# Six high-part buffers, and low parts written over the raw expert slabs

## The chip, the cores and the metric

The kernel runs on one core of a Trainium2 chip. The metric is the device time of one execution in microseconds (us). The core's engines are TensorE (PE, matmuls; PEld is its weight load), VectorE (DVE), ScalarE (ACT), GpSimd (POOL) and SyncE (SP, which here only issues DMAs). Each has its own instruction queue and works through it in order; they meet through semaphores.

## What is computed

A two-layer encoder trunk on 512 + 256 tokens of width 1024, all in float32. Layer 0 has a dilated window attention and a latent attention, layer 1 a neighbourhood attention; the change touches neither. Each layer ends in a mixture of experts in which every expert chooses its tokens (here 64 of the 512 and 32 of the 256, 96 rows per expert, 16 experts):

```python
def expert_choice_ffn(h, router, w_gate, w_up, w_down):
    ...
    aff = jax.nn.softmax((xt @ router).astype(jnp.float32), axis=-1)
    gate, idx = lax.top_k(aff.T, cap)
    xe = xt[idx]
    hid = jax.nn.silu(jnp.einsum('ecd,edf->ecf', xe, w_gate)) * jnp.einsum('ecd,edf->ecf', xe, w_up)
    ye = jnp.einsum('ecf,efd->ecd', hid, w_down) * gate[..., None].astype(h.dtype)
    out = jnp.zeros_like(xt).at[idx.reshape(-1)].add(ye.reshape(-1, D))
```

Each of w_gate, w_up and w_down is 1024 x 1024 per expert.

## The kernel before

**Stages.** The program is a list of stages, among them out0, ffn0, route0, moe0 and mix1 for layer 0, and out1, ffn1, route1, moe1 and final for layer 1. Behind every stage stands a barrier: each engine drains its work, adds one to the semaphore `ended`, and waits until all five have done so (end_phase, L247 to L249).

- ffn: ScalarE scales the normed rows, SP stores them to DRAM and then issues the loads of the first twelve weight slabs (sp_first, L1500), TensorE transposes the rows and computes the router's logits, VectorE evacuates the transposes times the gain (L336).
- route: VectorE runs softmax and top-k in a chain of small steps (L1397 to L1424), ScalarE one exponential, TensorE a few transposes. Beside that, ScalarE splits slabs 0 to 2 (act_split_early, L1530), GpSimd makes their low parts (pool_split_early, L1533), and SP loads three more slabs into the raw slots that come free (sp_early, L1524).
- moe: the experts.

**Exact products from split operands.** A float32 operand is split into a high part and a low part (the rest). A product is three passes: x_hi by w_hi, x_lo by w_hi, x_hi by w_lo. A weight slab is 256 rows of one matrix, 128 x 2 x 1024 in SBUF, 1 MB. An expert takes twelve slabs, four each for gate, up and down. For each slab:

1. SP loads it into one of twelve raw slots (load, L1490). Before that it waits until the low part of the slab twelve back has been made.
2. ScalarE copies it into one of three w_hi buffers (split_hi, L1537). Before that it waits until TensorE has used the slab three back (`used`).
3. VectorE writes raw minus high into one of three w_lo buffers (split_lo, L1544).
4. TensorE runs twelve matmuls of 512 columns (product, L1551 to L1563) and adds one to `used`.

**Order in the expert stage.** TensorE does gate and up of expert e, turns the gathered rows of e+1, does down of e-1, turns hid of e. ScalarE's program for an expert (act_step, L1634) is the high parts of its twelve slabs in order, with y of the expert before last and h_hi behind the third of them (index 2), silu behind the seventh, and x_hi of the next expert behind the last. VectorE's (dve_step, L1693) is the low parts in order, h_lo behind the fourth (index 3; behind index 2 in the run of the last down product), then x and hid behind the eleventh, and x_lo at the end. The first expert has only gate and up, eight slabs; the last down product stands alone at the end.

In the rows, `proj_ps` holds gate products, `score_ps` up products, `pT_ps` down products, and `o_ps` the transposes. `arena` is a large SBUF tensor of which the raw slots are a part, so a split reads `arena`.

**Memory.** w_hi lies over the tile x, x_hi to h_lo over hT, and w_lo over aT. All of them are free in the expert stage.

## Time and profile before

| | us |
|---|---|
| median of 3 runs (lowest, highest) | 2584.22 (2580.78, 2592.97) |
| the profiled execution | 2582.14 |
| its span, first to last instruction | 2580.1 |
| TensorE busy | 2296.9 (89%) |
| VectorE busy | 1420.5 (55%) |
| ScalarE busy | 1288.0 (50%) |
| GpSimd busy | 319.5 (12%) |
| routing starts, layer 0 and layer 1 | 767.70, 1939.38 |

The span is the time that the trace covers; the execution's own time is 2.0 us longer. The mean granted clock of TensorE is 0.93 of full speed. The two expert stages, from the first expert matmul at 803 to about 1373 and from 1975 to about 2544, are nearly half of the span.

A row of a timeline is: start, duration, engine, line, operation, output<-input, shape, count, and in brackets the idle time of the engine before it with what released it. "PEq L248" means the queue of that engine at the barrier.

### The profile page before, as it was taken

How to read it: one execution, taken by the hardware profiler on the slowest of the kernel's cores; microseconds unless marked ns; L12 is line 12 of the kernel's file. 1: busy time of each engine (PE TensorE's matmuls, PEld its weight loads, DVE VectorE, ACT ScalarE, POOL GpSimd, SP SyncE). 2: the span in 40 equal slices, each digit the busy share in tenths (PEclk: the TensorE clock that was granted, in tenths of full speed). 3: DMA queues.
4: the chain of work that ended last, by engine and by line, in shares of the span. 5: the costliest groups of instructions: out<-in, count | busy, mean ns of one | idle time of the engine just before them, and what ended most of it. 6: DMA issues, size and time to landing. Idle time of an engine off the chain costs nothing. (4 is left out here: it accounts for less than half of the span.)

```text
span 2580.1 us, 32739 instructions
## 1 busy us (share of the span) xinstructions
PE 2296.9 (89%) x11472; PEld 1732.4 (67%) x11472; DVE 1420.5 (55%) x1984; ACT 1288.0 (50%) x1591; POOL 319.5 (12%) x198
## 2 busy tenths in 40 slices
PE   6999997999884999999993799999894999999993
PEld 3777864676773777777772788888683677777772
DVE  2212123343426888888883332232525898898883
ACT  2312213344323777777774243342423777777774
POOL 0000000000002122221111122131002122112210
PEclk9999997999976999999996899999886999999997
DMA  4110111000065999999973211010046899999983
GB/s 174 30 56 14 53 59 76 20 10 11 9 269 175 360 387 386 385 388 393 386 264 101 91 60 39 22 61 1 1 176 253 321 388 388 392 386 385 387 328 118
DMA packets 138375, 503.32 MB, mean 195 GB/s; under 512 B 14807, under 2 KB 23383, under 8 KB 136004
## 3 DMA queue, kind: packets, MB, share of 16 engines
q1 hardware_dynamic: 131140, 477.26, 48.5%
q0 software_dynamic: 7168, 25.17, 4.2%
q8 instruction: 42, 0.69, 0.1%
q14 instruction: 25, 0.20, 0.0%
HBM read 471.59 MB, written 32.31 MB: 195 GB/s over the span
## 5 line engine op out<-in xcount | busy, mean ns | idle before, releaser
L1547 DVE TENSOR_TENSOR w_lo<-arena,w_hi 128x2048 fp32r<-128x2048 f32 x378 | 860.3, 2289 | 151.1 <-ACT w_hi L1542 147.8
L1542 ACT ACTIVATE w_hi<-arena 128x2048 fp32r<-128x2048 f32 x384 | 735.5, 1917 | 287.3 <-PE pT_ps L1561 110.6
L576 ACT ACTIVATE arena<-proj_ps 128x384 f32<-128x384 f32 (+3 forms) x78 | 37.9, 486 | 369.1 <-PE proj_ps L552 244.4
L400 PE MATMUL score_ps<-arena 128*128 128x256 f32 (+6 forms) x576 | 176.1, 429 | 30.6 <-ACT arena L503 11.2
L1561 PE MATMUL proj_ps<-w_hi,x_hi 128*96 128x512 f32 x512 | 164.6, 403 | 11.0 <-DVE x_lo L1679 6.2
L1561 PE MATMUL pT_ps<-w_hi,h_hi 128*96 128x512 f32 x512 | 163.3, 400 | 9.2 <-DVE h_lo L1683 9.2
L495 ACT ACTIVATE arena<-pT_ps 128x512 f32<-128x512 f32 (+3 forms) x172 | 90.7, 527 | 159.6 <-PE pT_ps L411 159.0
L423 PE MATMUL o_ps<-arena 128*128 128x64 f32 (+1 forms) x1360 | 159.2, 260 | 7.3 <-ACT arena L495 3.6
L1561 PE MATMUL proj_ps<-w_hi,x_lo 128*96 128x512 f32 x512 | 161.6, 397 | 0.0
L1561 PE MATMUL proj_ps<-w_lo,x_hi 128*96 128x512 f32 x512 | 161.5, 396 | 0.0
L1561 PE MATMUL pT_ps<-w_hi,h_lo 128*96 128x512 f32 x512 | 161.3, 396 | 0.0
L1561 PE MATMUL pT_ps<-w_lo,h_hi 128*96 128x512 f32 x512 | 160.7, 395 | 0.0
L1561 PE MATMUL score_ps<-w_hi,x_hi 128*96 128x512 f32 x512 | 159.7, 393 | 0.4 <-DVE w_lo L1547 0.4
L1561 PE MATMUL score_ps<-w_hi,x_lo 128*96 128x512 f32 x512 | 159.7, 393 | 0.0
L1561 PE MATMUL score_ps<-w_lo,x_hi 128*96 128x512 f32 x512 | 159.7, 393 | 0.0
L423 PEld LDWEIGHTS o_ps<-arena 128*128 128x128 f32 (+1 forms) x1360 | 146.9, 178 | 18.7 <-issue 7.6
L578 DVE COPY arena<-proj_ps 128x384 f32<-128x384 f32 (+5 forms) x38 | 20.5, 539 | 233.5 <-PE proj_ps L552 162.4
L1737 POOL COPY moe_scatter_idx<-idxT 96x1 uint32 (+1 forms) x32 | 36.6, 1145 | 849.1 <-ACT arena L1632 849.1
L1547 POOL TENSOR_TENSOR w_lo<-arena,w_hi 128x2048 fp32r<-128x2048 f32 x6 | 26.9, 4508 | 922.6 <-ACT w_hi L1542 922.6
L400 PEld LDWEIGHTS score_ps<-arena 128*128 128x128 f32 (+1 forms) x576 | 90.9, 199 | 56.5 <-issue 24.5
L503 ACT ACTIVATE arena<-arena,nmax 128x256 f32<-128x256 f32 (+5 forms) x216 | 98.4, 456 | 59.8 <-DVE nmax L454 58.7
L310 PE MATMUL proj_ps<-ident,arena 128*128 128x128 f32 x192 | 43.1, 391 | 79.7 <-ACT arena L293 57.7
(177 smaller groups left out, 4076.1 us busy)
## 6 DMA issues: line engine op xcount, KB each, us to landing
arena<-w_gate SPq DMA_DIRECT2D x128, 1024.0 KB, 8.1
arena<-w_up SPq DMA_DIRECT2D x128, 1024.0 KB, 9.5
arena<-w_down SPq DMA_DIRECT2D x128, 1024.0 KB, 8.4
arena<-w_c SPq DMA_DIRECT2D x12, 1024.0 KB, 4.8
arena<-w_out SPq DMA_DIRECT2D x2, 4096.0 KB, 12.5
arena<-w_a SPq DMA_DIRECT2D x2, 3072.0 KB, 13.3
residual_rows<-x SPq DMA_DIRECT2D x12, 512.0 KB, 2.6
normed_rows<-arena SPq DMA_DIRECT2D x12, 512.0 KB, 3.4
```

What stands on the lines that cost most here:

```text
L310: last = pe.transpose(proj_ps[:, half, c * P:(c + 1) * P], self.xn[:, t, k * P:(k + 1) * P], ident[:])
L400: last = pe.matmul(score_ps[:u.nq, j % 2, u.cols(i)], q(u, h), k(u, h), start=True, stop=True)
L423: last = pe.matmul(o_ps[:u.nq, 0, i * HD:(i + 1) * HD], self.pT[:u.kt, b, at:at + u.nq], v(u, h, t), start=(m == 0), stop=(m == len(u.tile ...
L495: act.activation(self.pT[:u.kt, b, :w], pT_ps[:u.kt, b, :w], ACT.Copy).then_inc(self.pT_in, 1)
L503: last = act.activation(self.probs[:u.nq, b, u.cols(i)], src[:u.nq, b, u.cols(i)], ACT.Exp, scale=-1.0 if self.bias else 1.0, bias=nmax[:u ...
L576: return eng.activation(dst, src(bank), ACT.Copy, scale=1.0 if scale is None else scale)
L578: return eng.tensor_copy(dst, src(bank))
L1542: act.activation(w_hi[:, self.part_slot(run, i)], self.raw[:, slot], ACT.Copy).then_inc(self.w_hi, 1)
L1547: dve.tensor_tensor(w_lo[:, slot], self.raw[:, self.raw_slot(run, i)], w_hi[:, slot].bitcast(F32), ALU.subtract).then_inc(self.w_lo, 1)
L1561: last = pe.matmul(bank[:CAP, half], a[:, c], w[:, slot, j, half * 512:(half + 1) * 512], start=(c == 0 and n == 0), stop=(c == DC - 1 and ...
L1737: pool.tensor_copy(self.scatter_idx[:CAP, :], idxT[:CAP, bass.ds(e, 1)]).then_inc(self.relisted, 1)
```

## The change

- There are six high-part buffers in place of three: w_hi (three, over x) and w_hi_more (three, over aT, where w_lo was).
- A slab's low part is written over its raw slab. There is no w_lo buffer any more; `w_lo[i]` is raw slot i.
- A load into a raw slot waits for `used` of the slab twelve back, in place of its low part.
- SP's three loads during routing (sp_early) are gone. They are now the first ones of the expert stage.
- ScalarE's early high parts are six in place of three. They move from behind the exponential in route to the end of ffn, behind a wait for the stored rows.
- GpSimd's early low parts are six in place of three, and move from route to ffn.

```diff
-PARTS = 3
+PARTS = 6
...
-            w_hi = part("w_hi", PARTS, SL, FF)
+            w_hi = [part("w_hi", PARTS // 2, SL, FF)]
...
-            w_lo = part("w_lo", PARTS, SL, FF)
+            w_hi.append(part("w_hi_more", PARTS // 2, SL, FF))
+            w_lo = [part(f"w_lo{i}", SL, FF) for i in range(RAW)]
...
+            def hi(self, run, i):
+                half, slot = divmod(self.part_slot(run, i), PARTS // 2)
+                return w_hi[half][:, slot]
+
+            def lo(self, run, i):
+
+                return w_lo[self.raw_slot(run, i)][:]
+
             def load(self, sp, run, e, i, first=False):
...
-                    sp.wait_ge(self.w_lo, after(self.number(run, e, i) - RAW))
+                    sp.wait_ge(self.used, after(self.number(run, e, i) - RAW))
...
-                    for i in range(NS + PARTS, 3 * NS):
+                    for i in range(NS, 3 * NS):
                         self.load(sp, "step", e0 + 1, i)
...
-            def sp_early(self, l):
-                def f(sp):
-                    for i in range(NS, NS + PARTS):
-                        self.load(sp, "step", NE * l + 1, i)
+            def act_split_early(self, l):
+                def f(act):
+
+                    act.wait_ge(rows_stored, 16 * 2 * NT * (l + 1))
+                    for i in range(PARTS):
+                        self.split_hi(act, "first", NE * l, i)
                 return f
...
-                act.wait_ge(self.used, after(n - PARTS))
-                act.activation(w_hi[:, self.part_slot(run, i)], self.raw[:, slot], ACT.Copy).then_inc(self.w_hi, 1)
+                if run != "first" or e or i >= PARTS:
+                    act.wait_ge(self.used, after(n - PARTS))
+                act.activation(self.hi(run, i), self.raw[:, slot], ACT.Copy).then_inc(self.w_hi, 1)
...
-                dve.tensor_tensor(w_lo[:, slot], self.raw[:, self.raw_slot(run, i)], w_hi[:, slot].bitcast(F32),
+                dve.wait_ge(self.w_hi, after(self.number(run, e, i)))
+                dve.tensor_tensor(self.lo(run, i), self.raw[:, self.raw_slot(run, i)], self.hi(run, i).bitcast(F32),
...
-                      "out0": [outs[0].act, norms["ffn0"].act_squares], "ffn0": [norms["ffn0"].act], "route0": [routes[0].act, experts.act_split_early(0)], "moe0": [experts.act(0)],
+                      "out0": [outs[0].act, norms["ffn0"].act_squares], "ffn0": [norms["ffn0"].act, experts.act_split_early(0)], "route0": [routes[0].act], "moe0": [experts.act(0)],
...
-            run(pool, {"route0": [experts.pool_split_early(0)], "route1": [experts.pool_split_early(1)], "moe0": [experts.pool(0)], "mix1": [mix_c.pool_early], "c": [mix_c.pool], "moe1": [experts.pool(1)]})
+            run(pool, {"ffn0": [experts.pool_split_early(0)], "ffn1": [experts.pool_split_early(1)], "moe0": [experts.pool(0)], "mix1": [mix_c.pool_early], "c": [mix_c.pool], "moe1": [experts.pool(1)]})
```

The same edit stands for ffn1 and route1. What it moves on ScalarE, from the scaling of the rows (L293 before, L294 after) to the first expert; `route_exped` is the wait of routing's exponential. Before:

```order
L293 ACTIVATE arena<-x,rstd 128x1024 x5
L1384 ACT_TABLE_LOAD [waits route_exped]
L1384 ACTIVATE arena<-arena 128x96 [waits ended]
L1542 ACTIVATE w_hi<-arena 128x2048 [waits moe_used,moe_w_in0]
L1542 ACTIVATE w_hi<-arena 128x2048 [waits moe_used,moe_w_in1]
L1542 ACTIVATE w_hi<-arena 128x2048 [waits moe_used,moe_w_in2]
L1615 ACTIVATE x_hi<-arena 128x768 [waits moe_x_in,ended]
```

ScalarE at the same place in the changed kernel:

```order
L294 ACTIVATE arena<-x,rstd 128x1024 x5
L1551 ACTIVATE w_hi<-arena 128x2048 [waits moe_w_in0,rows_stored]
L1551 ACTIVATE w_hi<-arena 128x2048 [waits moe_w_in1]
L1551 ACTIVATE w_hi<-arena 128x2048 [waits moe_w_in2]
L1551 ACTIVATE w_hi_more<-arena 128x2048 [waits moe_w_in3]
L1551 ACTIVATE w_hi_more<-arena 128x2048 [waits moe_w_in4]
L1551 ACTIVATE w_hi_more<-arena 128x2048 [waits moe_w_in5]
L1385 ACT_TABLE_LOAD [waits route_exped]
L1385 ACTIVATE arena<-arena 128x96 [waits ended]
L1623 ACTIVATE x_hi<-arena 128x768 [waits moe_x_in,ended]
```

The splits have moved ahead of the exponential and of the barrier that it waits for, and are six. GpSimd, from the program's start to the first gather of layer 0, before:

```order
L1866 UNCONDITIONAL_BRANCH [waits barrier_Pool_Activation_PE_DVE_SP_gather]
L1547 ISA [waits ended]
L1547 TENSOR_TENSOR w_lo<-arena,w_hi 128x2048 [waits moe_w_hi_made,ended]
L1547 TENSOR_TENSOR w_lo<-arena,w_hi 128x2048 [waits moe_w_hi_made] x2
L1729 COPY moe_gather_idx<-idxT 96x1 [waits moe_x_turned,ended]
L1732 DMA arena<-normed_rows,moe_gather_idx 96x1024 [waits moe_listed]
```

GpSimd at the same place in the changed kernel:

```order
L1874 UNCONDITIONAL_BRANCH [waits barrier_Pool_Activation_PE_DVE_SP_gather]
L1555 ISA [waits ended]
L1555 TENSOR_TENSOR w_lo<-arena,w_hi 128x2048 [waits moe_w_hi_made,ended]
L1555 TENSOR_TENSOR w_lo<-arena,w_hi 128x2048 [waits moe_w_hi_made] x2
L1555 TENSOR_TENSOR w_lo<-arena,w_hi_more 128x2048 [waits moe_w_hi_made] x3
L1737 COPY moe_gather_idx<-idxT 96x1 [waits ended,moe_x_turned]
L1740 DMA arena<-normed_rows,moe_gather_idx 96x1024 [waits moe_listed]
```

Three more splits stand between the first ones and the gather. The `ended` for which the first split waits is that of the stage before ffn now, and was that of ffn before.

## Rows read from the trace of the kernel before

**Rows 1.** Chain of work in time order, layer 1: start us, us, what.

```profile
2111.47 11.09 PE proj_ps L1561 x48
...
2146.05 11.09 PE proj_ps L1561 x48
...
2530.25 13.37 PE pT_ps L1561 x48
```

**Rows 2.** Busy us (instructions) per engine in one expert's stretch, clock, DMA share, GB/s.

```profile
2081.00:2115.00 34.00, 34.00 (x159) 24.09 (x158) 30.77 (x17) 25.61 (x17) 6.70 (x4) 1.00 1.03 390
```

**Rows 3.** Timeline of VectorE, first instruction of routing in each layer.

```profile
767.70 0.48 DVE L1397 MEMSET arena<- 48x512 f32 x1 [6.15 <-PEq L248]
...
1939.38 0.48 DVE L1397 MEMSET arena<- 48x512 f32 x1 [7.10 <-SPq L248]
```

**Rows 4.** Timeline of TensorE, the last logits of ffn0.

```profile
760.62 6.85 PE L1369 MATMUL pT_ps<-router_sb,hT 128*128 128x16 f32 x32
```

**Rows 5.** Timeline of GpSimd in route0, and its first work behind it.

```profile
772.53 13.45 POOL L1547 TENSOR_TENSOR w_lo<-arena,w_hi 128x2048 fp32r<-128x2048 f32 x3 [772.08 <-ACT w_hi L1542]
793.42 0.18 POOL L1729 COPY moe_gather_idx<-idxT 96x1 uint32<-96x1 uint32 x1 [7.45 <-DVEq L248]
```

**Rows 6.** GpSimd splits by tile and line: ns min/median/max, first and last start us.

```profile
L1547 POOL TENSOR_TENSOR w_lo<-arena,w_hi x6: 4494/4504/4527, 772.5 to 1953.1; 128x2048 fp32r<-128x2048 f32 x6
...
L1171 POOL TENSOR_TENSOR c_v_lo<-arena,c_v_hi x4: 4495/4514/4520, 1406.2 to 1686.4; 128x2048 fp32r<-128x2048 f32 x4
```

**Rows 7.** Timeline of SP, the issue of the first four slab loads in each layer.

```profile
742.15 4.15 SPq L1497 DMA_DIRECT2D arena<-w_gate  x4
...
1919.16 3.67 SPq L1497 DMA_DIRECT2D arena<-w_gate  x4
```

**Rows 8.** DMA issues of 742:743, 1919.1:1920, 749:750.5: count, size, us to landing.

```profile
arena<-w_gate SPq DMA_DIRECT2D x1, 1024.0 KB, 7.9
...
arena<-w_gate SPq DMA_DIRECT2D x1, 1024.0 KB, 6.8
...
arena<-w_up SPq DMA_DIRECT2D x2, 1024.0 KB, 18.3
```

**Rows 9.** Timeline of VectorE in mix1.

```profile
1406.68 4.62 DVE L334 TENSOR_TENSOR n_lo<-arena,n_hi 128x256 fp32r<-128x256 f32 x2 [1.05 <-ACT n_hi L356]
```

**Rows 10.** VectorE's evacuation of the transposes in mix0 and ffn, all of them.

```profile
L336 DVE TENSOR_TENSOR hT<-proj_ps,gcol x36: 678/691/692, 22.1 to 1931.6; 128x512 f32<-128x512 f32 x36
```

**Rows 11.** Timeline of TensorE, its data waits at the first expert of layer 1.

```profile
1996.40 0.70 PE L1561 MATMUL score_ps<-w_hi,x_hi 128*96 128x512 f32 x2 [0.21 <-DVE w_lo L1547]
...
2006.20 1.17 PE L1561 MATMUL proj_ps<-w_hi,x_hi 128*96 128x512 f32 x2 [2.27 <-DVE w_lo L1547]
```

**Rows 12.** The page's groups: busy us, mean ns | idle before, its releaser.

```profile
L1561 PE MATMUL pT_ps<-w_hi,h_hi 128*96 128x512 f32 x512 | 163.3, 400 | 9.2 <-DVE h_lo L1683 9.2
```

**Rows 13.** Timeline of ScalarE ahead of the last down product.

```profile
2525.09 1.91 ACT L1542 ACTIVATE w_hi<-arena 128x2048 fp32r<-128x2048 f32 x1 [0.85 <-PE pT_ps L1561]
2526.91 1.09 ACT L1632 ACTIVATE arena<-pT_ps,gateT 96x1024 f32<-96x1024 f32 x1
2527.90 0.79 ACT L1619 ACTIVATE h_hi<-o_ps 128x768 fp32r<-128x768 f32 x1
```

**Rows 14.** Timeline of VectorE at the same place.

```profile
2527.03 2.29 DVE L1547 TENSOR_TENSOR w_lo<-arena,w_hi 128x2048 fp32r<-128x2048 f32 x1 [0.47 <-ACT w_hi L1542]
2529.24 0.95 DVE L1683 TENSOR_TENSOR h_lo<-o_ps,h_hi 128x768 fp32r<-128x768 f32 x1
```

**Rows 15.** DMA issues of 2052:2087 and 2433:2468, the up slabs.

```profile
arena<-w_up SPq DMA_DIRECT2D x4, 1024.0 KB, 10.9
...
arena<-w_up SPq DMA_DIRECT2D x5, 1024.0 KB, 9.1
```

**Rows 16.** As rows 2: routing of layer 0, and a stretch ahead of the last product.

```profile
768.00:793.00 25.00, 1.80 (x8) 0.83 (x8) 20.18 (x54) 6.96 (x5) 13.45 (x3) 0.50 0.72 265
...
2527.70:2528.70 1.00, 0.00 (x0) 0.00 (x0) 1.00 (x1) 0.99 (x2) 0.64 (x1) 0.59 0.00 0
```

More of the change, by code:

```diff
@@ L1517, in f @@
                         slot = self.raw_slot("step", s)
-                        sp.wait_ge(self.w_lo, after(self.number("step", e1, s) - RAW))
+                        sp.wait_ge(self.used, after(self.number("step", e1, s) - RAW))
                         sp.dma_start(self.raw[:, slot], w_down[l, NE - 1, s * SL * P:(s + 1) * SL * P, :].rearrange("(c p) n -> p c n", p=P)
@@ L1521, in sp @@
                 return f
-            def sp_early(self, l):
-                def f(sp):
-                    for i in range(NS, NS + PARTS):
-                        self.load(sp, "step", NE * l + 1, i)
-                return f
-            def act_split_early(self, l):
-                return lambda act: [self.split_hi(act, "first", NE * l, i) for i in range(PARTS)]
+            def act_split_early(self, l):
[3 more added lines that the diff above has]
+                        self.split_hi(act, "first", NE * l, i)
+                return f
             def pool_split_early(self, l):
@@ L1540, in split_hi @@
                 act.wait_ge(self.w_in[slot], 16 * uses)
-                act.wait_ge(self.used, after(n - PARTS))
-                act.activation(w_hi[:, self.part_slot(run, i)], self.raw[:, slot], ACT.Copy).then_inc(self.w_hi, 1)
+                if run != "first" or e or i >= PARTS:
+                    act.wait_ge(self.used, after(n - PARTS))
+                act.activation(self.hi(run, i), self.raw[:, slot], ACT.Copy).then_inc(self.w_hi, 1)
             def split_lo(self, dve, run, e, i):
-                n, slot = self.number(run, e, i), self.part_slot(run, i)
-                dve.wait_ge(self.w_hi, after(n))
-                dve.tensor_tensor(w_lo[:, slot], self.raw[:, self.raw_slot(run, i)], w_hi[:, slot].bitcast(F32),
+                dve.wait_ge(self.w_hi, after(self.number(run, e, i)))
+                dve.tensor_tensor(self.lo(run, i), self.raw[:, self.raw_slot(run, i)], self.hi(run, i).bitcast(F32),
                                   ALU.subtract).then_inc(self.w_lo, 1)
@@ L1554, in product @@
                     pe.wait_ge(self.w_lo, after(self.number(run, e, i)))
-                    slot = self.part_slot(run, i)
+                    hi, lo = self.hi(run, i), self.lo(run, i)
                     for j in range(SL):
                         c = (i - i0) * SL + j
-                        passes = [(a_hi, w_hi), (a_lo, w_hi), (a_hi, w_lo)]
+                        passes = [(a_hi, hi), (a_lo, hi), (a_hi, lo)]
                         for n, (a, w) in enumerate(passes):
                             for half in range(2):
-                                last = pe.matmul(bank[:CAP, half], a[:, c], w[:, slot, j, half * 512:(half + 1) * 512],
+                                last = pe.matmul(bank[:CAP, half], a[:, c], w[:, j, half * 512:(half + 1) * 512],
                                                  start=(c == 0 and n == 0), stop=(c == DC - 1 and n == 2))
@@ L1828, in _ @@
             run(sp, {"mix0": [load_x], "a": [mix_a.sp, a_stores_landed], "join": [mix_a.join_sp, mix_b.sp_early], "b": [outs[0].sp, mix_b.sp],
-                     "out0": [store_x(0)], "ffn0": [store_rows(0)], "route0": [experts.sp_early(0)], "moe0": [experts.sp(0)],
+                     "out0": [store_x(0)], "ffn0": [store_rows(0)], "moe0": [experts.sp(0)],
                      "mix1": [reload_x(0, "mix1"), mix_c.sp_first, mix_c.sp_early], "c": [outs[1].sp, mix_c.sp],
-                     "out1": [store_x(1)], "ffn1": [store_rows(1)], "route1": [experts.sp_early(1)], "moe1": [experts.sp(1)],
+                     "out1": [store_x(1)], "ffn1": [store_rows(1)], "moe1": [experts.sp(1)],
                      "final": [reload_x(1, "final"),
```

4 lines of the change are left out of this document (2 added, 2 removed).

## The prediction

> **What bounds the kernel now.** I read the chain of work in order of time first, then the busy time of one stretch of an expert stage, then each stage boundary by itself.
>
> Inside an expert stage the chain is TensorE alone. A product of 48 matmuls takes 11.1 us, and the gate product comes again after 2146.05 - 2111.47 = 34.6 us, which is one expert [rows 1]. In the stretch 2081:2115 TensorE is busy 34.00 of 34.00 us at the full granted clock, ScalarE 25.6 and VectorE 30.8 [rows 2]. These two split the weight slabs and wait for TensorE to free a buffer. So more buffers between them and TensorE have nothing to remove in the steady part. What can move lies in three places, each passed twice, once per layer: the stage with the norm and the logits (ffn) and the barrier behind it, the first expert, and the last expert.
>
> **The barrier ahead of routing.** Every stage ends with a barrier of all five engines (end_phase). In layer 0 VectorE starts routing at 767.70, released by TensorE; in layer 1 at 1939.38, released by SP, whose last work there is the issue of the twelve slab loads [rows 3]. TensorE's logits end at 760.62 + 6.85 = 767.47, so the barrier itself costs 0.23 us [rows 4]. GpSimd does nothing in ffn today. Its three low-part splits run inside routing, from 772.53 for 13.45 us, and then it waits 7.45 us more for VectorE: they are hidden [rows 5].
>
> The change moves the GpSimd splits from route to ffn, and makes them six. They then stand ahead of the ffn barrier, and routing can't begin before the last is done. For layer 0:
> - The first high part needs slab 0, issued at 742.15 [rows 7] and landed 7.9 us later, at 750.05 [rows 8]. It also waits for all row stores; the last of them is issued just ahead of that load and is half its size, so I take it as landed by then.
> - ScalarE's split takes 1.9 us [rows 13], the hand-over to GpSimd an estimated 0.1 us. GpSimd starts at about 752.1.
> - One GpSimd split of this size takes 4.49 to 4.53 us in the ten places of these rows [rows 6], and three in a row took 13.45 us. Six take 26.9 us: the last ends at 779.0. The later slabs don't hold it up. A load issued around 750 lands within 18.3 us [rows 8], at 768, and GpSimd comes to the sixth slab at 774.5.
> - With the barrier's 0.2 us routing starts at 779.2 in place of 767.7: **+11.5 us**.
>
> Layer 1: slab 0 issued at 1919.16, landed 6.8 us later at 1925.96 [rows 7, 8], GpSimd from 1928.0 to 1954.9, routing at 1955.2 in place of 1939.4: **+15.8 us**. Together +27.3 us. Behind the barrier stand TensorE, VectorE and the gathers, and nothing between routing's start and the first expert matmul gets shorter, since that is top-k, gather and transposes, not splits. The granted clock is 0.50 there already [rows 16], the lower of TensorE's two levels, so I let the longer wait cost no clock.
>
> Does GpSimd keep its 4.5 us beside VectorE's work of ffn? What the rows show of the two together: two small VectorE subtractions with both inputs in SBUF took 4.62 us where a GpSimd split, the first of L1171 at 1406.2, had just begun [rows 6, 9]; an instruction of twice their size takes 0.69 us [rows 10], and no split of that row took over 4.52 us. The one that came second stood still. VectorE's ffn work, L336, is that instruction of 0.69 us; it reads proj_ps and gcol, so one input is in PSUM. No row shows that form beside a GpSimd split. If it contends and comes first, GpSimd waits at most 0.69 us for each of the 5 and 2 that are left after its start, 5 us in all. If it comes second, VectorE waits, and TensorE's logits with it, under the cover of the GpSimd chain. I take nothing, as the top-k with its single input in SBUF leaves three splits at 13.45 us, and keep 5 us for the upper end. The Trainium skill (SBUF — State Buffer, "Who interferes with whom") has a rule for this: a VectorE instruction with two SBUF inputs contends with a GpSimd one that reads SBUF, and one with at most a single SBUF input doesn't. By that rule the term is nothing; a rule that let every overlap contend would give the 5 us.
>
> **The first expert.** Slabs 3 to 5 are ready when TensorE starts, in place of being split behind it. What that saves is what TensorE waits for today: 0.21 us ahead of slab 7. The longer gap, 2.27 us ahead of the second expert's first slab (slab 8), stays [rows 11]: its high part stands behind x_hi of the second expert in ScalarE's program, its low part behind that, with six buffers as with three. Gain 0.2 us a layer: **-0.4 us**.
>
> **The last expert.** Here the number of buffers is on the path. TensorE waits 9.2 us for h_lo in the two layers, 4.6 us each time [rows 12]. ScalarE's high part of slab 2 starts at 2525.09, when TensorE has freed a buffer; behind it in program order stand y at 2526.91 and h_hi at 2527.90 [rows 13]. VectorE's low part of that slab, 2527.03 to 2529.32, stands ahead of h_lo [rows 14]. With six buffers both parts can be made three slabs, 8.3 us, earlier. Then y starts at 2525.1, h_hi ends at 2525.1 + 0.99 + 0.79 = 2526.9, h_lo takes 0.95, and TensorE goes on at 2527.9 in place of 2530.25: 2.3 us a layer, **-4.6 us**. The cover for the earlier low parts is VectorE's time from about 2515, when hid can be done, to 2526.9: 12 us for four splits of 2.29 us. If it doesn't hold, the 4.6 us are lost.
>
> After this gap the last product takes 13.37 us where 11.1 is usual [rows 1], since the clock has fallen: 2.3 us. The mean clock of 2527.7 to 2528.7 is 0.59 [rows 16], so it fell at about 2527.9, just when TensorE would now go on. The shorter gap recovers between nothing and 2.3 us a layer. I take nothing, as the fall comes no later than the restart by these rows, and keep 4.6 us for the lower end.
>
> **Loads.** A raw slab is now free when TensorE has used it, not when its low part is made, and the three loads issued during routing (sp_early) move behind TensorE's first slabs. The lead of a load over its use is then 11 slabs of 2.77 us (11.1 / 4), 30.5 us. The slower loads, those of the up slabs, land within 10.9 us of their issue early in the layer and 9.1 us late in it [rows 15], so the queue isn't building up, and 15 us or more are left when the two splits (1.9 + 2.3 us) are taken off. Cost nothing; those 15 us are the cover.
>
> **Sum.** 27.3 - 0.4 - 4.6 = +22.3 us. The profiled execution took 2582.14 us, 2580.1 of them the span: 2604.4 us. It is 2.1 us under the median of the three runs, on which the sum gives 2606.5. I say 2605.
>
> **Rivals.**
> - The clock holds across the shorter gap in one layer or both: 2602 or 2600. For it: the fall came within 0.2 us of the new restart. Against: the restart can slip as easily. 0.15.
> - The splits don't get ahead, since ScalarE and VectorE go in order and stand at silu, y and hid, and the gain at the end is lost; or VectorE holds GpSimd up in ffn. Either gives 2609. Against both: the 12 us and the top-k above. 0.13.
> - Not slower: the low parts don't hold the barrier. That needs all six by 767.5 in layer 0, 15.4 us or 2.6 us each, and by 1939.1 in layer 1, 11.1 us or 1.85 each. VectorE takes 2.29 us for the same work, GpSimd never under 4.49. Only the gains would stand then: 2577. 0.05.
> - The loads come late, since twelve slabs are held in place of fifteen. It decides once a load takes more than about 26 us to land, against 10.9 now. If TensorE waited one landing of 10 us in each layer: 2625. 0.03.
>
> My forecast has 0.62, and 0.02 is for what I don't see. **Range:** 2598, both clocks held and 2 us for the scatter of the runs, to 2613, both costs of the second rival on the sum (2604.4 + 4.6 + 5, less 1). A measurement of this kernel tells 0.5% from no change, here 13 us. Slower by more than that: 0.89. Within it: 0.09, the third rival and a barrier cost of half my size. Faster by more needs gains that no wait of TensorE holds: 0.02.
>
> **What would show it.** Right: VectorE's first memset of routing follows a wait released by GpSimd, at about 779 in layer 0, and six GpSimd splits of 4.5 us stand without gaps before it; an expert keeps 34.6 us; TensorE's wait for h_lo is about 2.3 us. Wrong: splits under 3 us, or a barrier released by another engine; an expert longer than 34.6 us with TensorE waiting for w_lo; a longer stretch from routing's start to the first expert matmul.

## The result, and the profile after

The changed kernel takes 2604.85 us (median of 5 runs, 2602.91 to 2607.26). Timed in turn with it, the kernel before takes 2591.30 us (5 runs, 2580.78 to 2592.97). The ratio is 1.0065, with a 95% interval of [1.0042, 1.0088]: slower by 0.65%. (The quotient of the two medians alone is 1.0052; the ratio lies at that of the means, 2605.2 and 2588.4.) The two profiled executions lie further apart than these medians: 2582.14 and 2602.91 us, spans 2580.1 and 2600.9, a difference of 20.8 us. Why 20.8 in the one and 13.5 in the other is a question of its own, which experiment 9 takes up.

First the stages, from the first instructions of the timelines. "Gate" is the first gate matmul of an expert, "ffn" its first VectorE instruction, "routing" VectorE's first memset.

| us | before | after | difference |
|---|---|---|---|
| start to ffn, layer 0 | 733.39 | 733.60 | +0.2 |
| ffn to routing, layer 0 | 34.31 | 45.90 | **+11.6** |
| routing to first gate | 35.78 | 35.71 | -0.1 |
| first gate to second gate | 31.51 | 30.46 | -1.1 |
| second gate to last down product | 524.23 | 521.78 | -2.5 |
| last down product to ffn, layer 1 | 551.16 | 550.19 | -1.0 |
| ffn to routing, layer 1 | 29.00 | 45.24 | **+16.2** |
| routing to first gate | 35.65 | 35.70 | +0.1 |
| first gate to second gate | 31.17 | 30.93 | -0.2 |
| second gate to last down product | 524.05 | 522.07 | -2.0 |
| last down product to its last scaling (y) | 13.39 | 12.94 | -0.5 |

Two lines carry the loss, and both end at the barrier ahead of routing. The timeline of VectorE in the changed kernel, the first instruction of routing in each layer (it answers to [rows 3]):

```profile
779.50 0.48 DVE L1398 MEMSET arena<- 48x512 f32 x1 [17.75 <-POOLq L249]
...
1962.88 0.48 DVE L1398 MEMSET arena<- 48x512 f32 x1 [17.08 <-POOLq L249]
```

TensorE and SP are named as releasers before, the queue of GpSimd (POOLq) is now, and the wait is 17 us in place of 6 or 7. The name alone isn't proof (experiment 2 has a row where it misleads); the end of GpSimd's work is. The timeline of GpSimd, both layers (it answers to [rows 5, 6]):

```profile
752.40 13.51 POOL L1555 TENSOR_TENSOR w_lo<-arena,w_hi 128x2048 fp32r<-128x2048 f32 x3 [751.95 <-ACT w_hi L1551]
765.88 13.40 POOL L1555 TENSOR_TENSOR w_lo<-arena,w_hi_more 128x2048 fp32r<-128x2048 f32 x3
...
1935.78 13.51 POOL L1555 TENSOR_TENSOR w_lo<-arena,w_hi 128x2048 fp32r<-128x2048 f32 x3 [134.88 <-ACT w_hi L1551]
1949.25 13.40 POOL L1555 TENSOR_TENSOR w_lo<-arena,w_hi_more 128x2048 fp32r<-128x2048 f32 x3
```

Six splits of 4.5 us stand without a gap: 765.88 + 13.40 = 779.28, and routing starts 0.22 us later. In layer 1 they end at 1962.65, and routing starts 0.23 us later. VectorE's ffn work doesn't disturb them, nor they it. Two of its rows while GpSimd splits:

```profile
755.20 0.69 DVE L337 TENSOR_TENSOR hT<-proj_ps,gcol 128x512 f32<-128x512 f32 x1 [3.47 <-PE proj_ps L311]
756.05 0.69 DVE L337 TENSOR_TENSOR hT<-proj_ps,gcol 128x512 f32<-128x512 f32 x1 [0.16 <-PE proj_ps L311]
```

They take 0.69 us, as in [rows 10]. The steady part hasn't moved. The chain of work in time order, layer 1 (it answers to [rows 1]):

```profile
2100.57 11.08 PE proj_ps L1569 x48
...
2135.14 11.08 PE proj_ps L1569 x48
...
2551.58 12.91 PE pT_ps L1569 x48
```

An expert is 2135.14 - 2100.57 = 34.57 us, as before. TensorE's waits at the first and the last expert, timeline of layer 1 (to set beside [rows 11, 12]):

```profile
2029.51 1.17 PE L1569 MATMUL proj_ps<-w_hi,x_hi 128*96 128x512 f32 x2 [2.81 <-DVE w_lo L1555]
...
2551.58 0.86 PE L1569 MATMUL pT_ps<-w_hi,h_hi 128*96 128x512 f32 x2 [2.22 <-DVE h_lo L1691]
```

The wait for h_lo has halved, 4.59 to 2.22 us. The wait of 0.21 us ahead of slab 7 is gone. The wait for the second expert's first slab is still there. Why the wait for h_lo halved is seen in the timeline of ScalarE, ahead of the last down product (it answers to [rows 13]):

```profile
2548.73 1.11 ACT L1640 ACTIVATE arena<-pT_ps,gateT 96x1024 f32<-96x1024 f32 x1 [6.33 <-PE pT_ps L1569]
2549.74 0.80 ACT L1627 ACTIVATE h_hi<-o_ps 128x768 fp32r<-128x768 f32 x1
2550.43 1.90 ACT L1551 ACTIVATE w_hi_more<-arena 128x2048 fp32r<-128x2048 f32 x1
```

ScalarE now stands ready 6.33 us before y; before, a split of 1.9 us stood between TensorE's last matmul and y. What is left of the wait is y, h_hi and h_lo one behind the other.

### The profile page after: what moved, and what is told of

Its sections match the earlier page's. It is cut to its first block and busy times, and to the rows that moved or that the text cites. A ratio compares the mean times of both kernels' runs of the same rounds, so it can differ in the third digit from the quotient of the medians.

```text
span 2600.9 us, 32756 instructions
## 1 busy us (share of the span) xinstructions
PE 2300.1 (88%) x11472; PEld 1737.0 (67%) x11472; DVE 1394.5 (54%) x1978; ACT 1262.2 (49%) x1591; POOL 341.8 (13%) x204
## 5 line engine op out<-in xcount | busy, mean ns | idle before, releaser
L1555 DVE TENSOR_TENSOR w_lo<-arena,w_hi_more 128x2048 fp32r<-128x2048 f32 x186 | 417.5, 2285 | 120.1 <-ACT w_hi_more L1551 120.1
L1555 DVE TENSOR_TENSOR w_lo<-arena,w_hi 128x2048 fp32r<-128x2048 f32 x186 | 419.4, 2282 | 28.4 <-ACT w_hi L1551 28.4
L1551 ACT ACTIVATE w_hi<-arena 128x2048 fp32r<-128x2048 f32 x192 | 356.3, 1904 | 29.9 <-PE proj_ps L1569 11.3
L1551 ACT ACTIVATE w_hi_more<-arena 128x2048 fp32r<-128x2048 f32 x192 | 356.5, 1903 | 5.4 <-DMA arena<-w_up 2.6
L1569 PE MATMUL score_ps<-w_hi,x_lo 128*96 128x512 f32 x376 | 117.3, 393 | 0.0
L1745 POOL COPY moe_scatter_idx<-idxT 96x1 uint32 (+1 forms) x32 | 5.7, 178 | 848.2 <-ACT arena L1640 848.2
L1569 PE MATMUL score_ps<-w_hi,x_hi 128*96 128x512 f32 x376 | 117.2, 392 | 0.0
L1569 PE MATMUL proj_ps<-w_hi_more,x_lo 128*96 128x512 f32 x368 | 114.9, 393 | 0.0
L1569 PE MATMUL proj_ps<-w_hi_more,x_hi 128*96 128x512 f32 x368 | 114.6, 392 | 0.0
```

The source lines that it names most:

```text
L1551: act.activation(self.hi(run, i), self.raw[:, slot], ACT.Copy).then_inc(self.w_hi, 1)
L1555: dve.tensor_tensor(self.lo(run, i), self.raw[:, self.raw_slot(run, i)], self.hi(run, i).bitcast(F32), ALU.subtract).then_inc(self.w_lo, 1)
L1569: last = pe.matmul(bank[:CAP, half], a[:, c], w[:, j, half * 512:(half + 1) * 512], start=(c == 0 and n == 0), stop=(c == DC - 1 and n == 2))
L1745: pool.tensor_copy(self.scatter_idx[:CAP, :], idxT[:CAP, bass.ds(e, 1)]).then_inc(self.relisted, 1)
```

## Experiments

In all of them the splits, the precision and the outputs are those of the kernel, and no work is left out. A span is that of one profiled execution, to be set against 2580.1 (before) and 2600.9 (after). A ratio is to the kernel before, timed in turn with the run, with its 95% interval; where none is given there was a single execution.

**1. Where the early low parts stand.** The changed kernel with GpSimd's six splits back in routing:

```diff
-            run(pool, {"ffn0": [experts.pool_split_early(0)], "ffn1": [experts.pool_split_early(1)],
+            run(pool, {"route0": [experts.pool_split_early(0)], "route1": [experts.pool_split_early(1)],
```

> The changed kernel, but GpSimd makes its six early low parts in the route stage, as the kernel before made its three; the high parts stay in ffn. My theory, that the cost is the barrier held by GpSimd: routing starts at about 767.9 in layer 0 again (779.5 in the changed kernel), six splits of 4.48 us end 26.9 us later, at 795.0, and hold the route barrier 1.6 us longer than the top-k does, so the span is 2600.9 - 28.0 + 3.2 = 2576 us. Rival, that the cost comes from writing low parts over raw slabs or from loads with three slabs less lead: the expert stages are what costs, the barrier's place changes little, and the span stays above 2595 us.

Measured: 2588.76 us (12 runs), ratio 0.9996 [0.9982, 1.0009], span 2584.6. The stage ffn to routing is back at 34.30 us in layer 0: the barrier's cost is gone. The span is 8.6 us above the 2576 of the forecast, mainly for two reasons. The ffn of layer 1 took 34.31 us in place of 29.00 (experiment 9), and routing to the first gate took 38.4 and 38.2 us in place of 35.7, of which the forecast had 1.6 us a layer. The latter is in the timeline of VectorE, layer 0:

```profile
769.14 1.09 DVE L1406 TENSOR_TENSOR arena<-arena 128x96 f32<-128x96 f32 x1
...
790.53 1.95 DVE L1418 CAST arena<-arena 32x32 f32<-32x32 uint32 x1
792.40 0.16 DVE L1419 CAST arena<-arena 16x32 f32<-16x32 uint32 x1
```

L1406 takes 0.26 us where no split runs beside it, and L1418 0.17. GpSimd's six splits run from 765.62 to 792.45, across both. Both stand still, 0.8 and 1.8 us, and both end as a split ends: L1406 at 770.23, when the first split is done (765.62 + 4.48 = 770.10), and L1418 at 792.48, when the last is (792.45). L1419, a CAST that comes behind it, takes 0.16. In layer 1 L1406 and L1418 take 1.08 and 1.97 us. The 2.7 us in layer 0 aren't the standstills' alone: GpSimd, busy until 792.45, could not have begun the gather before about 792.6 in any case, which is 1.2 us later than it would have without its longer chain. It began at 794.04.

**2 and 3. How many.** The changed kernel with three, and with five, of the low parts in ffn; VectorE makes the others at the first expert. The edit for three (for five, 5 stands in place of 3):

```diff
-                return lambda pool: [self.split_lo(pool, "first", NE * l, i) for i in range(PARTS)]
+                return lambda pool: [self.split_lo(pool, "first", NE * l, i) for i in range(3)]
...
-                    for i in range(PARTS, 2 * NS):
+                    for i in range(3, 2 * NS):
                         self.split_lo(dve, "first", e0, i)
```

> The changed kernel with three early low parts on GpSimd in ffn in place of six; VectorE makes slabs 3 to 5 in the expert stage. Barrier theory: in layer 0 three splits end at 765.9, ahead of TensorE's logits (767.7), no cost; in layer 1 they end some 2.8 us behind SP's last issue. Span 2600.9 - 11.8 - 13.4 = 2575.7 us. Rival, that any split in ffn costs by contention with VectorE or the row stores: ffn in layer 0 is longer than in the kernel before, and the span is above 2580 us.

> The changed kernel with five early low parts on GpSimd in ffn in place of six. Barrier theory: one split of 4.48 us less ahead of each barrier, span 2600.9 - 9.0 = 2591.9 us, routing of layer 0 at 775.0. Rival, that GpSimd's count doesn't matter but that it works there at all: within 1 us of 2600.9.

With three the span is 2579.5 (2575.7 expected), and ffn to routing 34.31 and 34.30 us. The ffn of layer 1 ran at TensorE's lower clock in this execution, where the forecast had taken 29.00 and 2.8 us for the splits; that is most of the difference. VectorE's first row of routing:

```profile
767.05 0.48 DVE L1398 MEMSET arena<- 48x512 f32 x1 [6.15 <-POOLq L249]
```

GpSimd is named as releaser, but its last split ends at 751.49 + 13.54 = 765.03. TensorE's logits end at 759.97 + 6.85 = 766.82, 0.23 us before routing, and the wait is the 6.15 us that it always was. So in layer 0 three are free, with 1.8 us to spare, and in layer 1 too in this execution. Where the ffn of layer 1 runs at the full clock they aren't (experiment 8). With five the span is 2592.2 (2591.9 expected), and ffn to routing 41.45 us in layer 0 and 40.74 in layer 1. That is 45.90 - 41.45 = 4.45 and 45.24 - 40.74 = 4.50 us less than with six: one split, no more and no less. The time beyond the free ones grows by the split, which is what a chain on one engine must show.

**4. The buffers alone.** Everything of the change but the early splits: three high and three low parts in routing, as before.

```diff
-                    act.wait_ge(rows_stored, 16 * 2 * NT * (l + 1))
-                    for i in range(PARTS):
+                    for i in range(3):
                         self.split_hi(act, "first", NE * l, i)
...
-            run(pool, {"ffn0": [experts.pool_split_early(0)], "ffn1": [experts.pool_split_early(1)],
+            run(pool, {"route0": [experts.pool_split_early(0)], "route1": [experts.pool_split_early(1)],
```

> The buffers alone: six high-part buffers, low parts over the raw slabs, loads that wait for used slabs; the early splits are three and in route as in the kernel before. Theory: the wait for h_lo falls from 4.59 to 2.2 us in each layer, nothing else moves: span 2580.1 - 4.7 = 2575.4 us, and up to 1 us less by the clock after the gap. Rival, that shorter load lead costs: TensorE waits for w_lo or w_hi in the expert stages and the span is above 2580 us.

Measured: 2578.61 us (12 runs), ratio 0.9958 [0.9944, 0.9973]: faster than both kernels. TensorE's waits in this kernel (us in total, times, longest):

```profile
PE proj_ps L1568 <- DVE w_lo L1554: 5.9, 2, 2.9
...
PE pT_ps L1568 <- DVE h_lo L1690: 4.5, 2, 2.2
```

The wait for h_lo is 4.5 us in place of 9.2, so that gain belongs to the buffers and needs none of the early splits. The span, 2580.2, was expected at 2575.4; the part ahead of the first ffn took 737.16 us in that execution and 731 to 734 in the others, and nothing of the change runs there. Another 1.2 us are in the ffn of layer 1 (30.23 us), where SP's last load issue ended at 1941.04, 0.34 us before routing.

**5. The barrier itself, not the splits.** The changed kernel, with GpSimd counting itself in at the ffn barrier ahead of its six splits. Nobody but TensorE, much later, needs them, and it waits for them by their own semaphore.

```diff
+                if n in ahead:
+                    eng.drain().then_inc(ended, 1)
+                    for f in steps.get(n, ()):
+                        f(eng)
+                    eng.wait_ge(ended, 5 * (phases.index(n) + 1))
+                    continue
```

> The changed kernel with one thing moved: GpSimd adds itself to the count of the ffn barrier ahead of its six splits and waits for the others behind them. The splits, their place in time and everything else stay. Barrier theory: routing starts at 767.9 in layer 0 and about 16 us earlier than in the changed kernel in layer 1, the splits end at 779 beside the top-k; span 2600.9 - 28.0 = 2572.9 us. Rival, that GpSimd's splits slow the stage by contention and not by the barrier: routing starts later than 770, or the top-k of 18 us gets longer; above 2580 us.

Measured: 2586.71 us (12 runs), ratio 1.0004 [0.9990, 1.0018], span 2579.7, where 2572.9 was expected. In layer 0 the barrier's cost is gone: 34.31 us from ffn to routing. The timelines of GpSimd, then of VectorE, show what came in its place:

```profile
751.12 13.53 POOL L1555 TENSOR_TENSOR w_lo<-arena,w_hi 128x2048 fp32r<-128x2048 f32 x3 [750.67 <-ACT w_hi L1551]
764.62 13.42 POOL L1555 TENSOR_TENSOR w_lo<-arena,w_hi_more 128x2048 fp32r<-128x2048 f32 x3
```

```profile
769.90 0.19 DVE L1405 RECIPROCAL arena<-arena 128x6 f32<-128x6 f32 x1
770.13 3.56 DVE L1406 TENSOR_TENSOR arena<-arena 128x96 f32<-128x96 f32 x1
```

L1406, the scaling of the softmax, takes 3.56 us where it takes 0.26 alone. Its end, 773.69, is the end of a GpSimd split: the fourth starts at 764.62 and each takes 4.47, so the fifth starts at 769.1 and ends at 773.6. The reduction, the reciprocal and the memsets beside the same splits keep their times. L1406 differs from them in that both its inputs are in SBUF (the CAST of experiment 1 has one input there, and writes there too). It reads 12,288 elements and stands still for a split of 262,144: coming second, it waits until the other has ended, however small it is itself. (I call this the lock below. It showed again in experiment 7, where L1406 took 3.50 and 2.70 us, and each time its end was a split's. No row here shows GpSimd coming second.) [rows 9] had shown the same standstill, and the forecast of this experiment left it out. Routing to first gate went from 35.7 to 39.1 us by it. In layer 1, L1406 met the end of a split and took 0.39 us.

In layer 1 the barrier's cost isn't gone. Ffn to routing took 32.59 us, though TensorE ran there as in the kernel before, at the full clock for its first batches, and was done at 1930.21 + 6.85 = 1937.06. The timelines of ScalarE, then of VectorE:

```profile
1939.74 1.91 ACT L1551 ACTIVATE w_hi_more<-arena 128x2048 fp32r<-128x2048 f32 x1 [0.65 <-DMA arena<-w_up]
```

```profile
1941.85 0.48 DVE L1398 MEMSET arena<- 48x512 f32 x1 [10.71 <-SPq L249]
```

SP is named, but its last load issue ended at 1938.61. ScalarE's sixth high part ended at 1941.65, 0.20 us before routing. By this trace, then, the high parts, which also moved ahead of the barrier, hold it next: 3.6 us against the 29.00 of before. That and the 3.4 us in routing of layer 0 make up the 6.8 us between forecast and span. In the changed kernel this is hidden behind GpSimd, and in executions with the ffn at the lower clock behind TensorE.

The Trainium skill (SBUF — State Buffer, "Who interferes with whom") has this as a rule, that a VectorE instruction with two SBUF inputs contends with a GpSimd one that reads SBUF, and that issue order decides who blocks. The rows agree, with 3.56 against 0.26 us, for the order in which VectorE comes second. They agree too where it says that one with a single SBUF input doesn't (L337, 0.69 us in both kernels), save in the modes with two ports, which it says a cast can enter; L1418's 1.95 us fits that, though no row names its mode.

**6. The lock, tested.** Experiment 5 with the scaling of the softmax made by ScalarE, six activations with a column each as scale, in place of L1406:

```diff
+                act.wait_ge(route_recip, self.l + 1)
+                for t in range(NT):
+                    last = act.activation(self.z[:, t], self.z2[:, t], ACT.Copy, scale=self.m[:, t:t + 1])
+                last.then_inc(route_aff, 1)
...
-                step(dve.reciprocal(self.m, self.m))
-                dve.tensor_tensor(self.z, self.z2, wide_m, ALU.mult).then_inc(route_aff, 1)
+                dve.reciprocal(self.m, self.m).then_inc(route_recip, 1)
```

> The changed kernel with GpSimd counted in at the ffn barrier ahead of its six splits, and with the scaling of the softmax made by six ScalarE activations with a column each as scale, in place of one VectorE instruction with two inputs in SBUF. Theory (that one instruction stood still behind a GpSimd split, 3.56 us in place of 0.26, and is what routing lost in layer 0): routing's start to the first expert matmul takes 36.0 to 37.0 us in layer 0 in place of 39.1 (six activations of 0.2 us and two hand-overs in place of 0.26), layer 1 36.0 to 36.8; span about 2577. Rival (the delay is of anything that uses SBUF beside GpSimd): 39 us or more in layer 0, with ScalarE's activations or VectorE's next instruction stretched.

The timeline of ScalarE:

```profile
770.12 1.30 ACT L1388 ACTIVATE arena<-arena 128x16 f32<-128x16 f32 x6 [0.55 <-DVE arena L1409]
```

Same place, same GpSimd splits beside it (764.59 for 13.42 us), and six activations take 1.30 us. Routing to first gate is 36.79 and 36.65 us, inside the forecast of 36.0 to 37.0 in layer 0 and of 36.0 to 36.8 in layer 1. The rival, that everything beside GpSimd suffers, would have left 39. Median 2581.77 us (12 runs), ratio 0.9980 [0.9967, 0.9994]. The span is 2583.2 where about 2577 was expected: the ffn of layer 1 took 34.31 us, and the mixer stage 554.08 (experiment 9). So six early splits can be had without a loss against the kernel before, but beside the 0.9958 of experiment 4, with three in routing, they bring no gain.

**7. Program order at the second expert.** Experiment 5 with slab 8's two parts ahead of the second expert's x (x_hi, x_lo) on ScalarE and VectorE:

```diff
+                    self.split_hi(act, "step", e0 + 1, 0)
                     self.act_x(act, e0 + 1)
-                    self.act_step(act, e0 + 1, y=False)
+                    self.act_step(act, e0 + 1, y=False, i0=1)
```

and the same on VectorE with split_lo and dve_x.

> The kernel of e5, and ScalarE and VectorE split slab 8, the first of the second expert, ahead of that expert's x parts. It tells whether the 2.3 us gap there is program order, as my prediction says: then TensorE's wait for w_lo goes, 2.3 us a layer, and with a shorter gap up to 1.5 us of low clock; span 2572.9 - 4.6 = 2568.3 us, or down to 2565. Rival, that the gap moves to x_lo or hid: TensorE waits for those as long, span 2572 to 2573 us.

Measured: 2582.49 us (12 runs), ratio 0.9981 [0.9968, 0.9994], span 2583.5. TensorE's waits list no w_lo in the expert stages any more:

```profile
PE proj_ps L1569 <- DVE x_lo L1688: 6.2, 2, 3.1
...
PE o_ps L1599 <- DVE arena L1699: 4.7, 2, 2.3
...
PE pT_ps L1569 <- DVE h_lo L1692: 4.5, 2, 2.2
```

So the wait that six buffers left standing was the order of the programs: first to second gate is 28.3 and 28.7 us. The span missed its 2568.3 by 15 us: L1406's standstill is in it in both layers, with 39.0 and 38.2 us from routing to the first gate, and the mixer stage and ffn of layer 1 took 588.3 us together in place of 580.2.

**8. Loads and the moved splits on the kernel before.** First, the kernel before with its raw slots freed by `used` and without the three early loads; then the kernel before with its three early high and low parts moved to ffn. The first:

```diff
-                    sp.wait_ge(self.w_lo, after(self.number(run, e, i) - RAW))
+                    sp.wait_ge(self.used, after(self.number(run, e, i) - RAW))
...
-                    for i in range(NS + PARTS, 3 * NS):
+                    for i in range(NS, 3 * NS):
```

> The kernel before with the load rule alone: a raw slab is free when TensorE has used it, and the three loads of the route stage come in the expert stage; three high and three low buffers as before. My term is nothing: span 2580.1 within 1 us. Rival, that the shorter lead costs: TensorE waits for w_lo behind late loads, span above 2585 us.

The second (ScalarE's three high parts move in the same way, behind the wait for the stored rows):

```diff
-            run(pool, {"route0": [experts.pool_split_early(0)], "route1": [experts.pool_split_early(1)],
+            run(pool, {"ffn0": [experts.pool_split_early(0)], "ffn1": [experts.pool_split_early(1)],
```

> The kernel before with its three early high and low parts moved from route to ffn, and nothing else. Barrier theory: no cost in layer 0 (the splits end at 765.9, logits at 767.5), 2.8 us in layer 1; span 2583 us. Rival (contention in ffn): 5 us or more in both layers, 2590 us.

The later loads cost nothing that can be told: TensorE's waits for w_lo are those of before (4.7 and 0.4 us in all, 4.8 and 0.4 before). The ratio, 1.0012 [0.9999, 1.0025] (10 runs), doesn't exclude a few us by itself. The span, 2582.2, is 1.1 us above the forecast's margin; 1.5 us more than before are in the gate product of layer 1's second expert, 14.09 us in place of 12.62 with the same wait ahead of it. The medians to landing are 7.9, 8.3 and 6.7 us for the gate, up and down slabs. The moved splits gave a span of 2588.4, 5.4 more than expected. In layer 0 they cost nothing, as said: ffn to routing 34.31. In layer 1 it took 32.09, with GpSimd's last split ending at 1932.67 + 13.48 = 1946.15 and routing at 1946.38. TensorE was done at 1945.23, so three splits held the barrier by 0.9 us here; the 32.09 are 3.1 us above the 29.00 of before. The mixer stage took 557.0 us, 6 us more than before, and the edit touches nothing there. That excess is what experiment 9 is about.

**9. Why executions of one kernel differ.** The kernel before, without any edit, for a second trace:

> The kernel before, unchanged, for another trace. Theory (ffn of layer 1 takes 29 us in executions in which TensorE's clock is still full at its start and 34.3 us in others, whatever the kernel): the stage from the ffn's first instruction to routing in layer 1 is either 29.0 to 30.5 us or 34.0 to 34.6 us, and nothing between. Rival (it is the kernel's own): 29.0 us as in the trace of before.

Its span is 2589.9, 9.8 us more than in the first trace. 5.3 of it are in the ffn of layer 1: routing - ffn = 1948.86 - 1914.55 = 34.31, against 29.00. 4.15 are in the mixer stage of layer 1 (555.31 against 551.16); the other stages agree within 0.5 us. (The values between 29.0 and 34.3 in other traces have other causes: by the ends of their work SP's issues held the barrier at 30.23 in experiment 4, ScalarE at 32.59 in experiment 5 and GpSimd at 32.09 in experiment 8.) The same logits on TensorE, in the first trace and then in the second:

```profile
1917.24 1.86 PE L1369 MATMUL pT_ps<-router_sb,hT 128*128 128x16 f32 x16
...
1926.32 3.43 PE L1369 MATMUL pT_ps<-router_sb,hT 128*128 128x16 f32 x16
```

```profile
1921.72 3.43 PE L1369 MATMUL pT_ps<-router_sb,hT 128*128 128x16 f32 x16
```

1.86 us is the price at 2.4 GHz, 3.43 the one at 1.2. In the first execution the first two batches of logits run at the full clock and the fourth at the lower one; in the second all do at the lower one. In the mixer stage the second execution has a drop that the first doesn't have, in this stretch (busy us per engine, clock, DMA share, GB/s; first and second trace):

```profile
1485.00:1510.00 25.00, 23.88 (x175) 20.95 (x176) 7.77 (x40) 10.00 (x30) 9.26 (x7) 1.00 0.22 73
```

```profile
1485.00:1510.00 25.00, 23.73 (x145) 20.44 (x144) 6.11 (x35) 9.49 (x29) 9.24 (x7) 0.80 0.22 70
```

TensorE was busy for 23.9 and 23.7 us, and did 175 matmuls in the one and 145 in the other, at a granted clock of 1.00 and 0.80. The other traces bear this out. From 1460 to 1810, five of the fourteen show such a drop, to 0.80 over one 25 us stretch in four and to 0.86 in the fifth, and not at the same place (from 1485 also in experiment 8's moved splits and in the first trace of experiment 10, from 1585 in experiment 6, from 1685 in experiment 7). These five have mixer stages of 554.0 to 557.0 us, the other nine of 550.2 to 551.2. What chooses between them isn't shown.

This bears on the question of the two differences. The runs of the kernel before fall in two groups, near 2582 and near 2591, and its trace was taken from the lower one, the second trace from the upper. That every run of the upper group has both the slow ffn and the slow mixer is not shown: five traces of other kernels have the slow ffn without the slow mixer. In the changed kernel the ffn of layer 1 ran at the lower clock (its logits take 3.43 us a batch), and it didn't matter, since GpSimd's chain is longer than either. That is also why the time of the changed kernel came out as forecast whatever the clock did in that ffn. With 34.3 us for that ffn, the barrier's cost in layer 1 is 45.24 - 34.3 = 10.9 us, not 16.2. With the gains at the experts, 6.3 us in the table, that makes 11.6 + 10.9 - 6.3 = 16.2 us against an execution with the same clock in ffn, and the median of before (2591.30) lies in the upper group. The mixer stage decides the rest: between the two traces with the lower clock in ffn, 2600.9 and 2589.9, the difference is 11.0, since the mixer took 5.1 us less in the changed kernel's. The 13.5 us of the medians lie between.

**10. The best version.** The buffers alone (experiment 4) with slab 8 ahead (experiment 7), in two traces:

> Buffers of the change (low part over the raw slab, six high parts), three parts split early in routing as before, and the high and low part of slab 8 ahead of the second expert's x in the programs of ScalarE and VectorE. Theory (the last expert's gain is the buffers', the second expert's wait for w_lo is program order, the early splits in ffn are only a cost): no wait for w_lo at the second expert (2.27 and 2.81 us in the changed kernel), 2.2 us for h_lo at the end, barrier ahead of routing under 0.3 us; span 2580.1 - 4.7 (last experts) - 2 x 2.5 (second expert) = 2570.4 us, ratio to the kernel before 0.994 to 0.998. Rival (VectorE's part of slab 8 delays x_lo of the second expert and the wait comes back as a wait for x_lo): span 2575 to 2580, ratio 0.997 to 1.000.

> The version with the buffers and slab 8 ahead, unchanged, for another trace. In its first trace the mixer stage of layer 1 took 554.1 us and the ffn 34.3, in the trace of before 551.2 and 29.0, and none of its eight times lay under 2573.4, though the waits removed would give 2570. Theory (the ffn of layer 1 always meets the low clock in this version, so that part of the gain is given back there): ffn 34.3 us again, mixer 550 to 555, span 2571 to 2577. Rival (scatter of single executions): ffn 29 to 32 us and a span of 2566 to 2571.

Measured: 2575.62 us (8 runs, 2573.42 to 2580.21), ratio 0.9954 [0.9938, 0.9971], and 2575.98 in the execution of the second trace; spans 2575.1 and 2574.0. It beats both kernels. The first span lies where the rival had put it (2575 to 2580), but not for the rival's reason: x_lo doesn't hold the second expert, whose first gate matmul comes directly behind the transposes:

```profile
829.07 0.92 PE L1598 MATMUL o_ps<-ident,arena 96*128 96x96 f32 x8 [2.33 <-DVE arena L1698]
830.02 1.16 PE L1568 MATMUL proj_ps<-w_hi,x_hi 128*96 128x512 f32 x2
```

First to second gate is 28.2 us in place of 31.5. But the 2570.4 of the forecast wasn't reached. The ffn of layer 1 took 34.31 us in both traces, in place of 29.00, and the mixer 554.1 and 550.6. The floor of the eight times, 2573.42, fits an ffn of 34.3 us each time. Two traces don't show that it must be so. Against experiment 4 (0.9958 [0.9944, 0.9973]) the extra edit isn't told apart by the medians.

## Why the prediction was right, step by step

- **Total.** 2605 was forecast, 2604.85 measured, and the profiled execution gave 2602.91 against a sum of 2604.4. Sign and size were right. The size was right as a time, less so as a difference: it was worked out from an execution of the lower group, and the interval of the ratio, from 1.0042, reaches under the 0.5% that I gave 0.09. The three times shown (2580.8, 2584.2, 2593.0) could have raised the question of two groups, and I read them as scatter. The time itself is no luck in layer 1: GpSimd's chain sets it at either clock. That the mixer of layer 1 ran without its drop in the changed kernel's trace, 4 us or more, is.
- **Barrier, layer 0: +11.5 forecast, +11.6 measured.** GpSimd started at 752.40 (752.1 forecast), its splits took 26.88 us (26.9), and routing began at 779.50 (779.2).
- **Barrier, layer 1: +15.8 forecast, +16.2 measured** between the two traces. The step is right by its own numbers, but its base holds only for some executions: the 29.0 us of ffn are the clock's luck in that trace. Against 34.3 us it is +10.9. The step also named GpSimd alone; ScalarE's six high parts end 31.7 us after the start of this ffn and would hold the barrier next (experiment 5).
- **GpSimd beside VectorE's ffn: nothing forecast, nothing measured.** (The allowance counted 5 and 2 instructions left after GpSimd's start; the timeline of before has 4 and 2, about 4 us.) The lock that I kept 5 us for is real, but what it stopped in these runs was the instruction with two SBUF inputs and a CAST inside SBUF, and ffn has neither.
- **First expert: -0.2 each forecast.** The wait ahead of slab 7 went, and the wait of the second expert stayed, both as said; experiment 7 shows its cause to be the one named. From the transposes ahead of it to the second gate it is 3.78 us after and 3.79 before; the wait reads 2.81 in place of 2.27 in layer 1 since the transposes took 0.98 us in place of 1.51. The stages moved by -1.1 and -0.2 us. The 0.8 us too many in layer 0 are the clock's, behind the wait for x_lo. The first 6 us there (columns as above), before and after:

```profile
803.40:809.40 6.00, 5.92 (x18) 4.01 (x19) 0.03 (x1) 0.95 (x1) 0.00 (x0) 0.65 0.18 60
```

```profile
815.20:821.20 6.00, 5.99 (x21) 4.11 (x22) 0.00 (x0) 1.60 (x1) 0.00 (x0) 0.77 0.26 70
```

  A mean of 0.77 in place of 0.65 over 6 us is 0.7 us of work.
- **Last expert: -2.3 each forecast, -2.4 in both layers for the wait itself, -2.5 and -2.0 for the stage.** Experiment 4 shows the buffers as the cause.
- **Clock after that gap: 0 taken, -0.5 measured.** The forecast was that the clock falls no later than the restart. It fell 0.4 us after it in layer 1 (0.1 us in layer 0). The granted clock of the changed kernel in three stretches, ahead of the restart at 2551.58 and behind it:

```profile
2550.60:2551.60 1.00, 0.02 (x1) 0.02 (x1) 0.93 (x1) 1.00 (x1) 0.69 (x1) 1.00 0.08 16
...
2551.58:2552.00 0.42, 0.42 (x2) 0.35 (x3) 0.00 (x0) 0.42 (x1) 0.42 (x1) 0.95 0.00 0
2552.00:2555.20 3.20, 3.20 (x9) 2.03 (x8) 2.29 (x1) 0.34 (x1) 0.37 (x1) 0.50 0.76 106
```

  The last product took 12.91 us, between the 13.37 of before and 11.08. So the rival in which the clock holds fell as well: behind a gap of 2.2 us the clock still went down, and what the shorter gap saved is a part of the low stretch.
- **Loads: nothing forecast, nothing measured** (experiment 8, and an unchanged 34.57 us for an expert).
- **The rival "not slower"** needed splits under 2.6 us. They took 4.5.

## What to carry to other kernels

Before work is moved ahead of a barrier, add up the chain of the engine that gets it and compare with what that barrier waits for today: in layer 0 three splits fitted with 2 us to spare, five cost 7.1 us and six 11.6. Do that sum for each engine that gets work, and for the shortest form of the stage: ScalarE's six splits, hidden everywhere else, held the barrier for 3.6 us once GpSimd was out of the way and TensorE ran at its full clock. Where only a late consumer needs the work, let its engine count itself in at the barrier first, but then look at what the other engines do beside it: here one small instruction with two SBUF inputs paid 3.3 us, which had been in the rows of before for a like pair. And take the parts of a change apart: these buffers alone were a gain, and the early splits hid it.

## What was not expected of the hardware

- A VectorE instruction of 128x96 elements took 3.56 us in place of 0.26 behind a GpSimd split of 128x2048, and a CAST of 32x32 took 1.95 in place of 0.17. The same scaling by ScalarE in the same place took 1.30 us, undisturbed.
- In the changed kernel the clock fell after TensorE had gone on working: to 0.50 from 0.4 us behind the restart, for 3.2 us, at a busy share of 1.00.
- In two executions of one program the same ffn took 29.00 and 34.31 us by the clock alone, and a mixer stage 551.2 and 555.3. The mixer's excess is one drop to 0.80, at a place that differs from trace to trace. What chooses stays open. A difference of 9 us between two traces of this kernel can be that and nothing else.
